# Another order of the same work: own-row products in fewer, longer groups on TensorE

### What does this kernel compute?

```python
h = rms_norm(x, g_in)                                   # x: 512 x 1024
u = h @ w_in
(q_a, k_a, v_a, q_idx, k_idx, w_idx, z_a,
 c_q, c_kv, k_rope, z_b, q_m, z_m) = split(u)
y_a = dsa_attention(...)      # 6 heads; an indexer's scores keep the top 128 keys of each query
y_b = mla_attention(...)      # 6 heads; keys and values from a latent of 128 columns
y_m = memory_attention(...)   # 4 heads, 256 memory tokens
y = concat([y_a * silu(z_a), y_b * silu(z_b), y_m * silu(z_m)])
x = x + y @ w_out
```

### What was edited?

Only the lists of `ORDER` change; no operation is added, taken away or altered. Where TensorE's list passes from tiles of 128 or 96 columns to tiles of 64 or back, the tile shape changes: 27 times in the list before, 21 times after. The lists of the other engines and of the loads are changed with it. Shown are the loads and TensorE; the lists of GpSimd, ScalarE and VectorE are reordered in the same manner (among others the squares `sq.0`, `sq.1`, `sq.3`, `sq.5` stand earlier on ScalarE, and `q_sum.0` later on VectorE).

```diff
     LOADS: """
-        x.0 row.0 x.1 ka.1 row.1 row.2 own.0 ka.2 x.2 ka.3 row.3 x.3 keys_own.0 row.4 row.5 x.4 keys_own.1 ka.4
-        keys_own.2 row.6 ka.5 ka.6 x.5 x.6 x_own.0 row.7 x.7 tab.0 keys_own.3 keys_own.4 keys_own.5 keys_own.6 ka.7
-        keys_own.7 u_split.0 gain_rows.0 weights.16 weights.17 weights.18 inadm.0 weights.19 weights.20 weights.21
-        u_split.1 weights.22 mask.0 mem.0 weights.23 weights.32 weights.24 weights.33 weights.34 weights.35 weights.25
-        weights.36 weights.37 weights.26 weights.38 weights.27 weights.28 mem_sum.0 weights.39 weights.29 weights.30
-        weights.31 weights.40 weights.41 weights.42 weights.43 weights.44 weights.45 weights.46 weights.47
+        x.0 row.0 x.1 ka.1 row.1 row.2 ka.2 mask.0 x.2 row.3 own.0 x.3 ka.3 x.4 x.5 row.4 keys_own.0 keys_own.1 ka.4
+        keys_own.2 x.6 row.5 x_own.0 ka.5 keys_own.3 row.6 ka.6 x.7 ka.7 tab.0 row.7 keys_own.4 keys_own.5 keys_own.6
+        keys_own.7 u_split.0 weights.16 gain_rows.0 weights.17 weights.18 inadm.0 weights.19 weights.20 weights.21
+        u_split.1 weights.22 weights.23 mem.0 weights.32 weights.33 weights.34 weights.24 weights.40 weights.35
+        weights.25 weights.36 weights.41 weights.26 weights.37 weights.27 weights.38 weights.28 mem_sum.0 weights.39
+        weights.29 weights.30 weights.31 weights.42 weights.43 weights.44 weights.45 weights.46 weights.47
...
     TENSOR: """
-        p.8.2 p.8.1 p.0.0 p.1.0 p.9.2 p.9.1 p.10.1 p.10.2 p.11.1 p.11.2 p.2.0 p.8.0 p.9.0 p.10.0 p.3.0 p.12.1 p.4.0
-        p.5.0 p.12.2 p.13.1 p.13.2 own_sum.0 x_sum.0 p.14.1 p.6.0 p.11.0 p.12.0 p.13.0 p.14.0 p.15.0 p.7.0 p.14.2
-        q_idx_T.0 p.15.1 c_sum.0 p.15.2 p.16.0 p.17.0 p.18.0 cq_T.0 p.16.1 p.17.1 kidx_T.0 p.16.2 p.17.2 rel.0 rel.1
-        p.19.0 rel.2 rel.3 p.18.1 cq_sum.0 b_kv.0 p.20.0 p.21.0 b_q.0 p.18.2 score.0 p.19.2 b_kv.1 p.19.1 b_kv.2 p.20.1
-        b_kv.3 p.21.1 p.22.0 p.23.0 ka_T.0 ka_T.1 p.20.2 p.21.2 p.22.1 b_T.0 b_T.1 p.22.2 b_T.2 b_T.3 p.23.1 b_T.4 b_T.5
-        p.23.2 b_q_T.0 ka_T.2 p.32.0 p.32.1 p.33.0 p.33.1 p.34.0 p.34.1 p.35.1 p.35.0 S.0 S.1 p.24.0 p.25.0 p.26.0 T.0
-        p.36.0 q_T.0 T.1 p.37.0 p.36.1 S.2 PV.0 PV.1 p.27.0 p.28.0 p.29.0 p.30.0 p.31.0 T.2 p.37.1 S.3 p.38.1 p.38.0
-        PV.2 p.39.0 p.39.1 S.4 y.0 T.3 S.5 p.40.0 PV.3 p.41.0 T.4 T.5 km_T.0 PV.4 PV.5 S.6 S.7 p.42.0 y.1 T.6 T.7 p.43.0
-        PV.6 PV.7 p.44.0 y.2 p.45.0 p.46.0 p.47.0
+        p.8.2 p.8.1 p.0.0 p.9.1 p.9.2 p.10.1 p.10.2 p.1.0 p.2.0 p.11.2 p.3.0 p.8.0 p.9.0 p.10.0 p.11.1 p.4.0 p.12.1
+        p.12.2 p.13.1 p.13.2 p.14.1 own_sum.0 p.5.0 x_sum.0 p.6.0 p.11.0 p.12.0 p.13.0 p.14.0 p.15.0 p.7.0 q_idx_T.0
+        p.15.1 p.14.2 c_sum.0 p.15.2 cq_T.0 p.16.0 p.17.0 p.18.0 p.16.1 p.17.1 kidx_T.0 p.16.2 p.17.2 rel.0 rel.1 p.18.1
+        rel.2 rel.3 p.18.2 cq_sum.0 b_kv.0 p.19.0 p.20.0 b_q.0 p.21.0 p.22.0 p.23.0 score.0 b_kv.1 p.19.1 b_kv.2 p.19.2
+        p.20.1 b_kv.3 p.20.2 p.21.2 ka_T.0 p.21.1 ka_T.1 p.22.2 b_T.0 b_T.1 p.22.1 b_T.2 b_T.3 p.23.1 b_T.4 b_T.5 p.23.2
+        ka_T.2 p.32.0 p.32.1 p.33.1 b_q_T.0 p.33.0 p.34.1 p.35.1 p.34.0 p.35.0 S.0 p.24.0 p.25.0 S.1 p.26.0 p.36.0 T.0
+        p.36.1 q_T.0 T.1 PV.0 S.2 p.27.0 PV.1 p.28.0 p.29.0 p.30.0 p.37.0 T.2 S.3 p.31.0 PV.2 p.37.1 p.38.0 S.4 p.39.0
+        p.38.1 p.39.1 y.0 S.5 T.3 p.40.0 p.41.0 PV.3 p.42.0 T.4 T.5 km_T.0 PV.4 PV.5 S.6 S.7 y.1 T.6 T.7 p.43.0 PV.6
+        PV.7 p.44.0 y.2 p.45.0 p.46.0 p.47.0
     """,

```

More of the change, by code:

```diff
@@ L95 @@
+        weights.25 weights.36 weights.41 weights.26 weights.37 weights.27 weights.38 weights.28 mem_sum.0 weights.39
+        weights.29 weights.30 weights.31 weights.42 weights.43 weights.44 weights.45 weights.46 weights.47
     """,
     GPSIMD: """
-        weights.8 weights.9 weights.10 weights.11 weights.12 weights.13 weights.14 own_sum.0 x_sum.0 weights.15
-        weights.16 weights.17 c_sum.0 weights.19 ka_sums.0 cq_sum.0 k_sums.0 weights.20 clear.0 weights.21 k_sums.1
-        k_sums.2 weights.22 k_sums.3 b_q_sum.0 weights.23 weights.32 weights.33 weights.34 weights.35 weights.36
@@ L100 @@
-        weights.37 q_sum.0 weights.38 weights.39 distances.0 mem_sum.0 distances.1 distances.2 km_sums.0
+        weights.8 weights.9 weights.10 weights.11 weights.12 weights.13 clear.0 weights.14 own_sum.0 weights.15 x_sum.0
+        weights.16 weights.17 c_sum.0 ka_sums.0 cq_sum.0 k_sums.0 weights.19 weights.20 weights.21 weights.22 k_sums.1
+        k_sums.2 k_sums.3 b_q_sum.0 weights.32 weights.23 weights.33 weights.34 weights.35 weights.36 weights.37
+        weights.38 q_sum.0 mem_sum.0 distances.0 distances.1 weights.39 distances.2 km_sums.0
@@ L101 @@
     """,
     SCALAR: """
[L103 to L111, removed]
+        ka.0 tables.0 x.0 sq.0 weights.8 sq.1 x.1 weights.9 x.2 sq.2 weights.10 sq.3 sq.4 x.3 weights.11 x.4 sq.5
+        weights.12 x.5 weights.13 x.6 weights.14 own_sum.0 x.7 sq.6 sq.7 weights.15 evac_q_idx.0 u_split.0 evac_ckv.0
@@ new lines @@
+        q_idx_T.0 evac_ka.0 evac_ka.1 weights.16 weights.17 evac_ka.2 sq_ka.0 sq_ka.1 evac_ka.3 sq_ka.2 weights.18
+        sq_ka.3 cq_T.0 kidx_T.0 sq_cq.0 rel.0 rel.1 weights.19 rel.2 rel.3 kn.0 weights.20 vb.0 weights.21 b_q.0
+        sq_b_q.0 weights.22 kn.1 vb.1 evac_qam.0 kn.2 vb.2 kn.3 weights.23 vb.3 weights.32 mem.0 ka_T.0 ka_T.1 mem.1
+        weights.33 b_T.0 b_T.1 b_T.2 b_T.3 b_T.4 evac_va.0 evac_va.1 weights.34 b_T.5 ka_T.2 weights.35 mem.2 evac_va.2
+        weights.36 sq_qam.0 b_q_T.0 evac_va.3 mem.3 S.0 S.1 T.0 weights.37 weights.38 T.1 q_T.0 mem_sum.0 S.2 T.2
@@ L112 @@
+        weights.39 gates.0 S.3 evac_mem.0 km_squares.0 evac_mem.1 yT.0 km_squares.1 T.3 S.4 S.5 T.4 T.5 km_T.0 S.6 S.7
+        yT.1 T.6 T.7 yT.2
     """,
     VECTOR: """
-        x.0 x.1 x.2 add.1 x.3 x.4 own_scale.0 add.2 add.3 x.5 x.6 add.4 add.5 x.7 add.6 add.7 x_sum.0 own_sum.0
-        q_idx_T.0 gains.0 u_split.0 evac_ckv.0 c_sum.0 weights.18 kidx_twice.0 inadm.0 ka_sums.0 kidx_T.0 cq_T.0
-        kr_rotate.0 rel.0 rel.1 rel.2 cq_sum.0 rel.3 ka_scale.0 k_sums.0 b_q_n.0 score.0 b_q_squares.0 topk.0 k_sums.1
@@ L117 @@
-        topk.1 k_sums.2 k_scale.0 k_scale.1 k_sums.3 topk.2 k_scale.2 topk.3 k_scale.3 topk.4 q_sum.0 topk.5 topk.6
-        mem.0 mem.1 topk.7 topk.8 topk.9 mem.2 S.0 S.1 topk.10 topk.11 topk.12 topk.13 topk.14 S.2 topk.15 distances.0
-        mem.3 S.3 scale_gates.0 y.0 S.4 km_sums.0 S.5 km_scale.0 scale_gates.1 y.1 S.6 S.7 scale_gates.2 y.2 out.0 out.1
+        x.0 x.1 x.2 add.1 add.2 x.3 x.4 own_scale.0 add.3 add.4 x.5 x.6 add.5 add.6 add.7 own_sum.0 x.7 x_sum.0
+        evac_ckv.0 q_idx_T.0 u_split.0 gains.0 c_sum.0 inadm.0 kidx_twice.0 weights.18 ka_sums.0 cq_T.0 kidx_T.0
@@ L120 @@
+        kr_rotate.0 rel.0 rel.1 rel.2 cq_sum.0 ka_scale.0 k_sums.0 rel.3 b_q_n.0 b_q_squares.0 score.0 topk.0 k_sums.1
+        topk.1 k_scale.0 k_sums.2 topk.2 k_sums.3 k_scale.1 k_scale.2 topk.3 k_scale.3 topk.4 topk.5 topk.6 mem.0 mem.1
+        topk.7 topk.8 mem.2 topk.9 topk.10 S.0 q_sum.0 S.1 topk.11 topk.12 topk.13 topk.14 S.2 topk.15 distances.0 mem.3
+        S.3 scale_gates.0 y.0 S.4 km_sums.0 S.5 km_scale.0 scale_gates.1 y.1 S.6 S.7 scale_gates.2 y.2 out.0 out.1
     """,
     TENSOR: """
-        p.8.2 p.8.1 p.0.0 p.1.0 p.9.2 p.9.1 p.10.1 p.10.2 p.11.1 p.11.2 p.2.0 p.8.0 p.9.0 p.10.0 p.3.0 p.12.1 p.4.0
```

### What did one profiled run look like?

One profiled execution on the slowest core, in us unless ns is written; L12 is line 12 of the kernel. 1 busy time (PEld: TensorE's weight loads), 2 busy tenths in 40 slices (PEclk: granted clock), 3 DMA queues, 4 the chain that ended last, 5 costly groups with the idle time before them and its releaser, 6 DMA issues.

```text
span 125.4 us, 2183 instructions; the slowest of 8 cores (124.4 to 125.4 us)
## 1 busy us (share of the span) xinstructions
PE 119.5 (95%) x721; PEld 84.9 (68%) x721; DVE 76.5 (61%) x166; ACT 73.9 (59%) x148; POOL 59.5 (47%) x70
## 2 busy tenths in 40 slices
PE   5979999999999999999999999999999999999980
PEld 2428887588847869686898899984465366675650
DVE  1211884098000785977899899992999965735320
ACT  4274830875028993447279876990889199764300
POOL 0044820543760398924989987250588291400000
PEclk9999999999999999999999999999999999999999
DMA  3999999999999994992768039289999999900002
GB/s 87 169 270 278 307 320 278 273 371 290 297 319 311 357 289 160 259 225 96 206 163 199 22 92 241 88 265 188 326 284 283 291 346 344 247 35 0 5 0 84
DMA packets 11262, 27.18 MB, mean 217 GB/s; under 512 B 1393, under 2 KB 3825, under 8 KB 11121
## 3 DMA queue, kind: packets, MB, share of 16 engines
q1 hardware_dynamic: 10802, 26.69, 72.5%
q10 hardware_dynamic: 448, 0.34, 1.1%
HBM read 26.76 MB, written 0.26 MB: 215 GB/s over the span
## 4 chain that ended last, share of the span: by engine, by line
PE 88%; DMA 5%; DVE 2%; POOL 1%; issue 1%; ACT 1%; ACTq 0%; DVEq 0%; POOLq 0%
PE bank L1133 19%; PE bank L1142 13%; PE bank L1145 13%; PE bank L1143 13%; PE bank L1109 9%; DMA w_raw<-in_w 5%; PE bank L1357 3%; PE bank L1322 2%; PE bank L1329 2%; PE bank L1152 2%; PE bank L1156 1%; PE bank L1154 1%; PE bank L1227 1%; POOL w_lo L600 1%; PE bank L1229 1%; PE bank L1228 1%
## 5 line engine op out<-in xcount | busy, mean ns | idle before, releaser
L600 POOL TENSOR_TENSOR w_lo<-w_raw,w_hi 128x608 fp32r<-128x608 f32 (+2 forms) x23 | 30.1, 1318 | 35.5 <-ACT w_hi L663 35.3
L1142 PE MATMUL bank<-w_hi,hT_hi 128*128 128x480 f32 (+1 forms) x64 | 24.4, 381 | 0.0
L1145 PE MATMUL bank<-w_lo,hT_hi 128*128 128x480 f32 (+1 forms) x64 | 23.1, 361 | 0.8 <-POOL w_lo L600 0.8
L1143 PE MATMUL bank<-w_hi,hT_lo 128*128 128x480 f32 (+1 forms) x64 | 22.9, 358 | 0.0
L663 ACT ACTIVATE w_hi<-w_raw 128x608 fp32r<-128x608 f32 (+2 forms) x24 | 14.7, 620 | 12.2 <-PE bank L1133 9.7
L866 DVE SCALAR_TENSOR_TENSOR hT_lo<-xT_raw,gain,hT_hi 128x512 fp32r<-128x512 f32 x8 | 8.5, 1067 | 14.6 <-ACT hT_hi L663 14.6
L1145 PEld LDWEIGHTS bank<-w_lo,hT_hi 128*128 128x128 f32 x64 | 12.0, 188 | 2.3 <-POOL w_lo L600 1.4
L1142 PEld LDWEIGHTS bank<-w_hi,hT_hi 128*128 128x128 f32 x64 | 12.0, 188 | 2.2 <-issue 1.3
L1143 PEld LDWEIGHTS bank<-w_hi,hT_lo 128*128 128x128 f32 x64 | 12.1, 189 | 1.2 <-issue 0.2
L1004 DVE MAX8 top<-score 128x8 f32<-128x512 f32 x16 | 11.0, 689 | 0.2
L1133 PE MATMUL bank<-w_raw,own_raw 128*64 128x392 f32 (+1 forms) x64 | 10.9, 472 | 0.0
(11 more groups left out here) (207 smaller groups left out, 242.2 us busy)
## 6 DMA issues: line engine op xcount, KB each, us to landing
w_raw<-in_w SPq DMA_DIRECT2D x16, 512.0 KB, 10.0
w_raw<-in_w SPq DMA_DIRECT2D x8, 388.0 KB, 10.1
xT_raw<-in_xT SPq DMA_DIRECT2D x8, 256.0 KB, 7.4
w_raw<-in_w SPq DMA_DIRECT2D x8, 256.0 KB, 5.0
w_raw<-in_w SPq DMA_DIRECT2D x7, 192.0 KB, 8.1
memT_raw<-in_memT SPq DMA_DIRECT2D x1, 1024.0 KB, 7.5
home_uq<-in_w SPq DMA_DIRECT2D x2, 512.0 KB, 4.9
home_kidx<-in_w SPq DMA_DIRECT2D x2, 512.0 KB, 5.8
```

The costliest lines, as they stand in the source:

```text
L600: nc.gpsimd.tensor_tensor(lo_of(c), raw_of(c), hi_of(c).bitcast(F32), ALU.subtract).then_inc(lo_pool_ready, 1)
L1142: nc.tensor.matmul(bank, t_hi[:, k, tile(t)], hi[:, cols], start=(k == 0), stop=False)
L1143: nc.tensor.matmul(bank, t_lo[:, k, tile(t)], hi[:, cols], start=False, stop=False)
L1145: return closes(key, nc.tensor.matmul(bank, t_hi[:, k, tile(t)], lo[:, cols], start=False, stop=(k == KC - 1)))
```

### How long did it take before?

| what | value |
|---|---|
| time, median of 3 runs | 127.56 us (127.51 to 127.74) |
| the profiled execution's own time, and its span | 127.23 us, 125.4 us |
| granted TensorE clock of the cores | 0.995 to 1.000 |
| busy: TensorE, VectorE, ScalarE, GpSimd | 119.5, 76.5, 73.9, 59.5 us |
| chain that ended last | TensorE 88%, DMA 5%, VectorE 2% |
| TensorE waited for VectorE, GpSimd, ScalarE | 1.4, 0.8, 0.2 us |

### What did the forecast say?

The prediction took TensorE to bound the kernel, busy for 95% of the span. Chunk 42's +0.87 us less 0.4 us for merged groups was given as +0.45 us, so 128.0 us, range 127.4 to 128.8 us.

### What happened to the run time?

New time over old: 1.0162, so slower.

| | before | after |
|---|---|---|
| time, median of 5 runs | 127.56 us (126.91 to 127.74) | 129.73 us (129.08 to 129.84) |
| ratio of the times | | 1.0162, 95% interval 1.0132 to 1.0192 |
| profiled execution: its time, its span | 127.23 us, 125.4 us | 129.24 us, 127.5 us |
| median core's span in it | 124.75 us | 126.0 us |

What follows compares the result with a forecast made beforehand.

Steps and rivals of the forecast that it cites:

- the forecast of +0.45 us: Whole kernel: moving chunk 42 costs 0.87 us and merging own-row groups saves 0.4 us, giving 128.0 us.
- The late loads: Last weight loads: some now wait for later chunks; no size given, only allowed for in the range's upper end.
- the upper end of 128.8 us: Top of the forecast range, allowing for the last weight loads, some of which now wait for later chunks.
- TensorE loses about 0.1 us at each change of tile shape: Steps into and out of 128x64 groups on TensorE: about 0.1 us each, 0.2 us per group merged away.
- Merging the own-row groups of chunks 19 to 23 saves 0.4 us: TensorE's list around chunks 19 to 23: three own-row groups become one, saving 0.4 us.
- Output chunk 42 filled a wait, and moved away it costs 0.87 us: Before y.1: chunk 42's 1.08 us row less about 0.2 us for two changes; the 2.38 us wait stays.
- The way named for the other side: Before y.1: exp comes earlier with VectorE less held up, chunk 42 costs nothing, 126.95 us; faster by over 0.2%: chance 0.2.
- the sum +0.87 - 0.4: Whole kernel: chunk 42's delay of 0.87 us less the 0.4 us saved by merged groups, given as +0.45 us.

### Why was the prediction wrong?

The main cause of the loss, and most of what the forecast of +0.45 us missed, is the order of the weight loads. It is about half of the 2.17 us: with only two loads put back the kernel took 128.49 us instead of 129.73, 1.24 us less, or 1.0 us by the ratios to the kernel before. In the new load order the output chunks 40 and 41 come early. They hold their buffers until their products at 108 to 110 us, and the loads of chunks 43 to 47 queue behind them: on the slowest core they were issued from 109.4 to 112.4 us, where before the last was issued at 105.7 us. They landed 5.6 to 10.5 us after issue, and TensorE there stood idle for 0.9 us before chunks 46 and 47, its products starting 1.33 us late in all. The same two loads moved alone in the kernel before made it slower by a ratio of 1.0112 (1.0048 to 1.0176), 1.4 us. The rest is TensorE's list: on the median core of the trace 0.83 us for the product of chunk 42 and 0.19 us for a new wait less the merged groups.

Point by point:

- **The late loads were named but put at nothing in the sum: this step failed.** The prediction said of the last weight loads that "some of which now wait for later chunks", gave them no term, and let the upper end of 128.8 us cover them. They cost about 1.0 to 1.24 us, and with them the time was 129.73 us. What was missing is the count, the time of issue and the rate: five loads of 512 KB are 2.6 MB, and the slowest core took from 109.4 to 122.9 us to have them. Between 112 and 123 us its DMA moved 224 GB/s on average. The Trainium skill, "HBM Reference", section Specifications (TRN2), gives about 358 GB/s as the effective share of one core; at that rate an estimate for the five loads would be 7.3 us. The trace shows less here, and the measurement decides. It was not an even rate either: 179, 270 and 316 GB/s in three slices of 3.19 us from 111.6 us on, then 45 GB/s in the slice in which the last load landed. Why the end of it was so slow stays open.
- **TensorE loses about 0.1 us at each change of tile shape: the size is right.** Consecutive products that start 0.22 to 0.23 us apart within one shape start 0.33 to 0.34 us apart across a change, in both kernels. That it is the shape alone is not shown, as the type of the product changes at the same places: behind transposes, which use full tiles too, the second product also starts 0.26 instead of 0.17 us behind the first (from 48.63 to 48.89 us on core 2 of the changed kernel), while the step into them is 0.18 us, as within one kind. The Trainium skill, "TensorEngine Tiling (Array Packing)", Key Properties, says that a change of tiling mode drains the engine; the trace agrees in that each change costs something, with 0.1 us, and no run here shows the draining itself.
- **Merging the own-row groups of chunks 19 to 23 saves 0.4 us: right, but taken back on the spot.** From the indexer's first product to the first scores of branch B, where both kernels do the same products, the median core took 34.63 us before and 34.82 us after. In it TensorE now waits 0.58 us, on every core, for VectorE to empty the bank of the indexer's score, as the same reordering took away the product that stood between the score and the next key product. Without this wait the stretch is 0.39 us shorter than before. The prediction had no such wait, and it turned a saving of 0.39 us into a loss of 0.19 us. A product put between score and keys removed the wait, and a wait of 0.7 us for ScalarE's copy of the keys took its place, with no gain (127.79 against 127.70 us). What the merge gives without either wait was not tried.
- **Output chunk 42 filled a wait, and moved away it costs 0.87 us: right.** TensorE's idle time before the transposes `y.1` of the output's second part grew from 0.25 to 1.27 us, and from the first scores of branch B to the scores of the memory branch M the median core took 28.38 us instead of 27.55, +0.83 us. Moved alone in the kernel before it cost 0.8 us; put back beside the two loads it gave 0.79 us. The way named for the other side, that VectorE and ScalarE come to the exp earlier, did not happen: from the scores of M to `y.1` it was 2.38 us in both kernels.
- **The parts do not simply add.** With chunk 42 alone put back the kernel took 129.66 us (4 runs, 129.01 to 130.38), as TensorE came earlier to weights that landed no earlier. The last product waits for the later of two chains, and while the loads were late only their chain counted on the slowest core.

As it is written the sum +0.87 - 0.4 gives +0.47 and not +0.45 us, which leaves the 128.0 us as they are. Even without the late loads the forecast of +0.45 us was too small by more than half for the median core: its `y.1` starts 1.08 us later. Of these 0.19 us are the new wait less the merged groups and 0.83 us chunk 42. With both loads and chunk 42 put back the kernel stayed 0.4% above the one before (ratio 1.0038, 1.0013 to 1.0064), about 0.5 us; 0.19 us of it is the wait less the merged groups, and nothing was run that splits the rest. TensorE's waits from 50 us on are the three named here, so what remains is not another wait behind that point. The new lists of the other engines, and of the loads before chunk 16, were never put back alone.

### What carries over to other kernels?

Where buffers are handed on in load order, moving one load forward changes which product every later load waits for: write the buffer map of the old and the new order side by side, and for the last loads add the time of the product that frees the buffer, the issue, and the bytes behind it at the rate that the trace shows at its worst. Give the result a term in the sum, and not only room in the range. A product that stands in a place where its engine would wait anyway is free, so taking it out to save two changes of 0.1 us costs nearly its whole length, here 0.8 us. Look for such fillers before merging groups, and judge by the slowest core, as a late load does not hit all cores alike.

### What was not expected of the hardware?

How long a 512 KB load took went with how many were issued at once. In the changed kernel with only the two loads put back, the last three, issued over 3.7 us, landed 4.2 to 5.9 us after issue on the slowest core; with the loads late, the five issued within 3 us after a pause took 5.6 to 10.5 us. That their number is the reason was not tried alone. On the eight cores, which ran the same program, TensorE's waits for these loads ranged from none to 2.9 us (in the kernel with chunk 42 put back alone). Why one core's loads land later than another's was not tried.
